# Opening of a hybrid decoder layer on one core: tokens as two tiles, the first norm's gain multiplied as a row, hi/lo split from the banks

## The chip, the core and the metric

One core of a Trainium2 chip runs the whole program. The metric is the device time of one execution in microseconds (us), lower is better. The profile comes from one execution of its own, whose time is given beside its span.

## What is computed

One layer with 256 tokens of width 1024, all in float32: three token mixers, merged by gates, and an expert network of 32 experts of which each token takes four. Only the first step matters here:

```python
def reference(x, mem, positions, norm_mix, w_in, ...):
    h = rms_norm(x, norm_mix[l])          # x / sqrt(mean(x^2) + 1e-6) * norm_mix
    z = h @ w_in[l]                       # one projection, its columns are shared out
    y_a = dilated_mixture_attention(z[..., OFF_AQ:OFF_AK], ...)
    y_b = rwkv7_time_mix(z[..., OFF_R:OFF_CQ], r_mu[l], ...)
    y_c = memory_cross_attention(z[..., OFF_CQ:OFF_GATE], rms_norm(mem, mem_norm[l]), ...)
    ...                                   # gates, w_branch, w_out, residual
    x = x + moe_ffn(rms_norm(x, norm_ffn[l]), router_w[l], router_b[l], ...)
```

## The kernel before

The program is written per engine, and every engine walks through the same list of stages, `ORDER` (line 91). Semaphores alone tie the engines together. PSUM has eight banks that go round: `claim` (line 411) takes the next one, `filled` (348) waits for its content and `drained` (354) for its evacuation.

**Precision.** The projections are done as three matmuls of a reduced-precision float type that together give float32: each operand is split into a high part (a rounded copy, made by ACT) and a low part (the rest, a subtraction on DVE). For the tokens these are `h_hi` and `h_lo` (channels on the partitions, 8 blocks of 128 channels, 256 tokens). The weights come in megabytes of 256 columns or of 512 rows; half a megabyte is a quarter: `w_hi` and `w_lo` hold four quarters. `high_parts` (1394) and `low_parts` (920) split the next quarters as far as the slots allow. In the stage `rz` (480, 994, 1447) PE runs 14 quarters through `channel_quarter` (444), 24 matmuls each (lines 451 to 453), four quarters being split ahead.

**Weights.** SP loads them into three raw slots in the order of `loads` (line 1789 on). The first three megabytes go out at once; from number 3 on SP waits until the quarters of the slot's last occupant have been split (line 1794). Ahead of number 3 it loads `mem` (line 1801). Numbers 0, 1, 2 and 3 carry quarters 0 and 1, 2 and 3, 4 and 5, 6 and 7.

**The opening.** ACT's queue issues the identity, every other one of the vector rows, and the positions (1402 to 1405); SP's issues x, the other rows, then the weights (1746 on). The rows are short vectors (norm gains, biases, 90 rows of 128 values) that PE turns into columns in the stage `vec` (425, 927). In the stage `normx`, ACT squares x and sums it up (1418), then issues constants, head gains and low-rank weights (1421 to 1426); POOL makes the reciprocal root (`root`, 1644); DVE multiplies x by it into `hx` (`scaled`, 963); PE transposes `hx` in four banks (`turn`, 430), token tile by token tile; DVE multiplies each bank by the gain, which by then is a column, into `h32` (`turned`, 969); ACT copies that into `h_hi` (1432), and DVE subtracts into `h_lo` (988). PE waits for all four parts of `h_lo` before `rz` (482). After `normx` each engine splits the first weight quarters. The stage `angle`, between the first and the second part of `rz`, squares `mem` on ACT, makes the rotary angles on DVE and their sines on ACT (934, 1434).

**The end.** After the mixers (up to about 460 us) come the routing and the experts: 402 MB of weights in a ring of eight slots of 2 MB, three matmul stages per expert (lines 812, 849, 872).

## Time and profile before

| | us |
|---|---|
| median of 3 runs (1441.5 to 1441.86) | 1441.69 |
| profiled execution | 1442.26 |
| its span | 1440.5 |
| PE busy in the span | 1305.8 (91%) |
| DVE busy | 501.0 (35%) |
| ACT busy | 286.9 (20%) |
| POOL busy | 70.3 (5%) |
| HBM read | 463.35 MB, 322 GB/s over the span |

The mean granted clock of PE over the span is 0.983 of its full speed. The profiled execution is 0.57 us above the median, and its span leaves 1.8 us of its own time outside. Shares of the span are averages over stages with different limits: what an engine is worth in a stage is read from that stage. In the rows, PE is the matmul, PEld its weight load, DVE the vector engine, ACT the scalar engine, POOL GpSimd, SP the engine that issues most DMAs; a letter q behind an engine's name is its sequencer or queue. "L451" is line 451 of the kernel before. An arrow in square brackets tells how long the engine sat idle before the instruction and what ended that.

### The profile page before, as it was taken

To read this page: it belongs to the slowest core of one execution; us is meant where nothing else is said; L and a number is where in the kernel's file an instruction comes from. 1 tells how busy PE (TensorE), PEld (TensorE's weight loads), DVE (VectorE), ACT (ScalarE), POOL (GpSimd) and SP (SyncE) were. 2 spreads that over 40 slices of the span, in tenths; PEclk is the share of its full clock that TensorE was granted. 3 is DMA by queue.
4 is the path that set the end of the run, shared out by engine and by line. 5 is a ranking of instruction groups with operands and counts; after the bars stand their busy time and mean duration, and the time that the engine had idled before them with its cause. 6 is when DMAs were issued, how large, how long until landed. Compare 5 with 4: busy or idle time off the path is not lost.

```text
span 1440.5 us, 20242 instructions
## 1 busy us (share of the span) xinstructions
PE 1305.8 (91%) x8265; PEld 714.1 (50%) x8265; DVE 501.0 (35%) x899; ACT 286.9 (20%) x585; POOL 70.3 (5%) x115
## 2 busy tenths in 40 slices
PE   5999998989899899999999889889998989888996
PEld 5847887877798443433433333333333333333332
DVE  4575445555753332322322232123221231213212
ACT  4534335433431110100100110001000110001000
POOL 0011123212000000000000000000000000000000
PEclk9999999999999999999999999999999999999998
DMA  9323333313157969999999999999999999999994
GB/s 288 118 81 125 118 119 117 118 60 118 60 175 269 403 277 429 427 427 428 427 429 428 427 429 428 429 428 429 429 427 429 429 429 429 429 429 427 428 429 196
DMA packets 69380, 465.26 MB, mean 323 GB/s; under 512 B 5678, under 2 KB 25864, under 8 KB 44616
## 3 DMA queue, kind: packets, MB, share of 16 engines
q1 hardware_dynamic: 67796, 462.48, 78.6%
q10 hardware_dynamic: 1524, 1.93, 0.5%
q8 instruction: 43, 0.70, 0.2%
q14 instruction: 17, 0.14, 0.0%
HBM read 463.35 MB, written 1.05 MB: 322 GB/s over the span
## 4 chain that ended last, share of the span: by engine, by line
PE 56%; DMA 30%; DVE 10%; issue 2%; ACT 1%; POOL 1%; DVEq 0%; ACTq 0%; SPq 0%; POOLq 0%
DMA ring<-in_exp_w 29%; PE bank L849 16%; PE bank L872 10%; PE bank L553 4%; PE bank L741 3%; PE bank L451 3%; PE bank L452 3%; PE bank L453 3%; PE bank L466 2%; PE bank L468 2%; PE bank L467 2%; PE bank L753 2%; DVE EA L1328 2%; PE bank L824 2%; DVE x L1303 1%
## 5 line engine op out<-in xcount | busy, mean ns | idle before, releaser
L849 PE MATMUL bank<-ring,merged 128*64 128x512 f32 x1536 | 341.5, 594 | 31.6 <-DMA ring<-in_exp_w 31.0
L1303 DVE TENSOR_TENSOR x<-x,bank 128x512 f32<-128x512 f32 x132 | 84.5, 681 | 679.6 <-PE bank L824 679.6
L849 PEld LDWEIGHTS bank<-ring,merged 128*64 128x64 f32 x1536 | 107.9, 137 | 260.2 <-issue 194.4
L872 PE MATMUL bank<-ring,EA 128*64 128x512 f32 x768 | 170.1, 595 | 24.0 <-DVE EA L1342 24.0
L1390 ACT ACTIVATE A<-bank 128x512 f32<-128x512 f32 x90 | 52.4, 598 | 478.0 <-PE bank L849 455.3
L924 DVE TENSOR_TENSOR w_lo<-ring,w_hi 128x1024 fp32r<-128x1024 f32 x78 | 97.0, 1252 | 93.0 <-ACT w_hi L1390 92.8
L872 PEld LDWEIGHTS bank<-ring,EA 128*64 128x64 f32 x768 | 53.5, 137 | 139.3 <-issue 108.5
L1390 ACT ACTIVATE w_hi<-ring 128x1024 fp32r<-128x1024 f32 x78 | 81.9, 1056 | 109.0 <-PE bank L468 67.9
L451 PE MATMUL bank<-h_hi,w_hi 128*128 128x256 f32 x304 | 91.5, 301 | 4.4 <-DVE w_lo L924 4.4
L1390 ACT ACTIVATE EA<-bank 128x512 f32<-128x512 f32 (+1 forms) x75 | 36.6, 492 | 290.5 <-PE bank L872 245.0
L452 PE MATMUL bank<-h_lo,w_hi 128*128 128x256 f32 x304 | 87.1, 287 | 0.0
L453 PE MATMUL bank<-h_hi,w_lo 128*128 128x256 f32 x304 | 87.1, 286 | 0.0
L824 PE MATMUL bank<-EA 64*128 64x512 f32 x264 | 74.5, 641 | 2.1 <-DVE x L1303 1.4
L812 PE MATMUL bank<-EA,xn 128*128 128x128 f32 x544 | 67.9, 279 | 2.0 <-DVE EA L1252 1.2
L812 PEld LDWEIGHTS bank<-EA,xn 128*128 128x128 f32 x544 | 64.9, 196 | 2.3 <-issue 1.3
L849 PE MATMUL bank<-PY,merged 128*64 128x512 f32 x256 | 58.0, 595 | 7.5 <-DMA PY<-in_exp_w 7.5
L466 PE MATMUL bank<-w_hi,h_hi 128*128 128x512 f32 x160 | 63.7, 398 | 0.0
L467 PE MATMUL bank<-w_lo,h_hi 128*128 128x512 f32 x160 | 62.4, 390 | 0.0
L468 PE MATMUL bank<-w_hi,h_lo 128*128 128x512 f32 x160 | 62.3, 390 | 0.0
L451 PEld LDWEIGHTS bank<-h_hi,w_hi 128*128 128x128 f32 x304 | 59.6, 196 | 5.5 <-issue 4.8
L849 PE MATMUL bank<-A,merged 128*64 128x512 f32 x256 | 58.0, 594 | 4.5 <-DMA A<-in_exp_w 4.5
L452 PEld LDWEIGHTS bank<-h_lo,w_hi 128*128 128x128 f32 x304 | 59.6, 196 | 0.5
(253 smaller groups left out, 1359.4 us busy)
## 6 DMA issues: line engine op xcount, KB each, us to landing
ring<-in_exp_w SPq DMA_DIRECT2D x144, 2048.0 KB, 31.8
PY<-in_exp_w SPq DMA_DIRECT2D x24, 2048.0 KB, 32.3
A<-in_exp_w SPq DMA_DIRECT2D x24, 2048.0 KB, 30.8
ring<-in_w_in SPq DMA_DIRECT2D x39, 1024.0 KB, 5.2
ring<-in_w_branch SPq DMA_DIRECT2D x6, 1024.0 KB, 5.4
ring<-in_w_mem_kv SPq DMA_DIRECT2D x4, 1024.0 KB, 5.2
A<-in_w_out SPq DMA_DIRECT2D x1, 2048.0 KB, 8.0
ring<-in_w_out SPq DMA_DIRECT2D x1, 2048.0 KB, 8.5
```

Of the source, the lines that this page charges most:

```text
L451: mm(bank[:, 0:T], hi[:, kc, :], h_hi[:, kc, :], start=(kc == 0), stop=False)
L452: mm(bank[:, 0:T], hi[:, kc, :], h_lo[:, kc, :], start=False, stop=False)
L453: ins = mm(bank[:, 0:T], lo[:, kc, :], h_hi[:, kc, :], start=False, stop=(kc == KC - 1))
L466: mm(bank[:, :], h_hi[:, kc, ts_], hi[:, k, :], start=(kc == 0), stop=False)
L467: mm(bank[:, :], h_hi[:, kc, ts_], lo[:, k, :], start=False, stop=False)
L812: ins = mm(XG[:, kc % 4 * 2 * CAP:(kc % 4 + 1) * 2 * CAP], xn[:, t, kc * P:(kc + 1) * P], G[:, t, :], start=(t == 0), stop=(t == NT - 1))
L824: mm((C0, C1)[half][:, :], GTw[s, t * P:(t + 1) * P], ysb[s, :], start=True, stop=True).then_inc(S("c_filled"), 1)
L849: ins = mm(bank[hs, :], xgT[:, j // 2, kc, j % 2 * CAP:(j % 2 + 1) * CAP], w[:, row * 2 * D + c * W:row * 2 * D + (c + 1) * W], start=(kc ...
L872: ins = mm(YB[hs, :], actT[:, (2 * c + s) * CAP:(2 * c + s + 1) * CAP], w[:, c * D + half * W:c * D + (half + 1) * W], start=(s + c == 0), ...
L924: tt(part_quarter(w_lo, q), raw_quarter(dve, q), part_quarter(w_hi, q).bitcast(F32), ALU.subtract).then_inc(S("w_lo_ready"), 1)
L1303: tt(x[:, t, s], x[:, t, s], (C0, C1)[half][:, :], ALU.add).then_inc(S("c_added"), 1)
L1390: return a.activation(o, i, ACT.Copy)
```

## The change

x is loaded as two transfers, one per token tile, and ACT squares each as it lands. The gain of the first norm is loaded as a row spread over all partitions (`mix_gain`), and DVE multiplies x by the root and by this row in one instruction per tile. PE transposes all tokens of the first four channel blocks, then of the other four. The banks are read twice: ACT copies `h_hi` out of them and DVE subtracts `h_hi` from them into `h_lo`; `h32` is gone. Ahead of that, ACT and DVE split weight quarter 0, and PE waits per four channel blocks inside quarter 0, not for the whole. The stage `vec` stands behind `normx`. ACT's queue issues its rows after the squares, SP's its rows after weight load 0. Positions, constants, head gains and low-rank weights go out on SP's queue after weight load 2. POOL runs two instructions of the root's kind at its start, on constants.

```diff
@@ -88,7 +88,7 @@
 NCONST = sum(c for _, c in CONST.values())
 
 
-ORDER = [("vec", 0), ("normx", 0), ("rz", 0), ("angle", 0), ("rz", 1), ("rz", 2), ("rz", 3), ("normm", 0), ("kk_raw", 0), ("lora", 0),
+ORDER = [("normx", 0), ("vec", 0), ("rz", 0), ("angle", 0), ("rz", 1), ("rz", 2), ("rz", 3), ("normm", 0), ("kk_raw", 0), ("lora", 0),
          ("kk", 0), ("ck", 0), ("bonus", 0), ("tilde", 0), ("cv", 0), ("tok", 0), ("cq", 0), ("ckq_T", 0), ("attn_s", 3), ("L", 0), ("attn_t", 3), ("gates", (2, 0)), ("inv_a", 0), ("gates", (2, 1)), ("inv_a", 1), ("gates", (2, 2)), ("inv_b", 1),
          ("gates", (2, 3)), ("inv_a", 2), ("aq", 0), ("inv_b", 2), ("ak", 0), ("inv_a", 3), ("av", 0), ("inv_b", 3),
          ("attn_s", 0), ("inv_a", 4), ("attn_t", 0), ("inv_b", 4), ("aq", 1), ("inv_a", 5), ("ak", 1), ("inv_b", 5),
@@ -262,9 +262,10 @@
         qT, kT = ch(A1[:, 2, :]), ch(A1[:, 3, :])
         vv, O = A1[:, 4, :].rearrange("p (t n) -> p t n", t=NT), A1[:, 5, :].rearrange("p (t n) -> p t n", t=NT)
         hx = PP[:, 0:2048].rearrange("p (t n) -> p t n", t=NT)
+        mix_gain = PP[:, 2048:3072]
         memx = A1[:, 0:2, :]
         rows = A1[:, 2, 0:P]
-        memT, h32 = merged, merged
+        memT = merged
         sg = [A1[:, 0, 0:T], A1[:, 0, T:2 * T]]
         gp = [A1[:, 1, 0:T], A1[:, 1, T:2 * T]]
 
@@ -291,6 +292,11 @@
             if name[0] in ("r", "g"):
                 return w.rearrange("p (k n) -> p k n", n=256)[:, :, i * P:(i + 1) * P]
             return w[:, i * 1024:(i + 1) * 1024].rearrange("p (k n) -> p k n", n=W)
+
+        def half_of(i):
+
+            half, t = i // 2, i % 2
+            return slice(None), slice(4 * half, 4 * half + 4), slice(t * P, (t + 1) * P)
 
         def to_split(done, upto, stage):
 
@@ -423,7 +429,6 @@
                 ins.then_inc(Filled(kind), 1)
 
             def vec(_):
-                pe.wait_ge(S("ident_landed"), 16)
                 pe.wait_ge(S("rows_landed"), 16 * len(ROWS))
                 done(nc.tensor.transpose(claim("vec")[:, 0:NROWS], rows[0:NROWS, :], ident[0:NROWS, 0:NROWS]), "vec")
 
@@ -441,6 +446,18 @@
                         ins = nc.tensor.transpose(bank[:, j * P:(j + 1) * P], src[:, t, c * P:(c + 1) * P], ident)
                     done(ins, kind)
 
+            def normx(_):
+
+                pe.wait_ge(S("ident_landed"), 16)
+                for half in range(2):
+                    for t in range(NT):
+                        pe.wait_ge(S("h_ready"), t + 1)
+                        bank = claim("hT", t, half)
+                        for j in range(4):
+                            c = 4 * half + j
+                            ins = nc.tensor.transpose(bank[:, j * P:(j + 1) * P], hx[:, t, c * P:(c + 1) * P], ident)
+                        done(ins, "hT")
+
             def channel_quarter(kind, idx, q):
 
 
@@ -448,6 +465,9 @@
                 pe.wait_ge(S("w_lo_ready"), q + 1)
                 hi, lo = part_quarter(w_hi, q), part_quarter(w_lo, q)
                 for kc in range(KC):
+                    if q == 0 and kc % 4 == 0:
+                        for t in range(NT):
+                            drained(pe, "hT", t, kc // 4)
                     mm(bank[:, 0:T], hi[:, kc, :], h_hi[:, kc, :], start=(kc == 0), stop=False)
                     mm(bank[:, 0:T], hi[:, kc, :], h_lo[:, kc, :], start=False, stop=False)
                     ins = mm(bank[:, 0:T], lo[:, kc, :], h_hi[:, kc, :], start=False, stop=(kc == KC - 1))
@@ -478,8 +498,6 @@
             quarters_used = [0]
 
             def rz(i):
-                if i == 0:
-                    pe.wait_ge(S("h_lo_ready"), 4)
                 q = FIRST_QUARTER[("rz", i)]
                 for c in range(quarters("rz", i)):
                     channel_quarter("rz", (4 * i + c,), q + c)
@@ -772,7 +790,7 @@
                     ins = mm(bank[:, 0:E], hnT[:, kc, t * P:(t + 1) * P], rw[:, kc, :], start=(kc == 0), stop=(kc == KC - 1))
                 done(ins, "rl")
 
-            stages = {"vec": vec, "normx": lambda _: turn("hT", hx, "h_ready"), "normm": lambda _: turn("mT", memx, "memn_ready"),
+            stages = {"vec": vec, "normx": normx, "normm": lambda _: turn("mT", memx, "memn_ready"),
                       "rz": rz, "lora": lora, "ckq_T": ckq_T, "ck": ck, "cv": cv, "cq": cq, "kk": kkn, "bonus": bonus, "tok": tok, "L": L,
                       "inv_a": inv, "inv_b": inv_b, "seq": seq, "gn": gn, "gn2": gn2, "av": lambda g: az("av", g),
                       "aq": lambda g: az("aq", g), "ak": lambda g: az("ak", g), "attn_s": attn_s, "attn_t": attn_t,
@@ -978,14 +996,16 @@
                              each(vcol(gain, 4 * half, 4), P), ALU.mult), kind)
 
             def normx(_):
-                scaled("x", x, hx, "h_ready", 0)
-                turned("hT", "norm_mix", h32)
+                dve.wait_ge(S("rstd_ready"), 1)
+                dve.wait_ge(S("gain_landed"), 16)
+                for t in range(NT):
+                    stt(hx[:, t, :], x[:, t, :], rst[:, t:t + 1], mix_gain, ALU.mult, ALU.mult).then_inc(S("h_ready"), 1)
+                low_parts(1)
                 for i in range(4):
-                    t, half = i // 2, i % 2
-                    s = (slice(None), slice(4 * half, 4 * half + 4), slice(t * P, (t + 1) * P))
+                    ps = filled(dve, "hT", i % 2, i // 2)
                     dve.wait_ge(S("h_hi_ready"), i + 1)
-                    drained(dve, "hT", t, half)
-                    tt(h_lo[s], h32[s], h_hi[s].bitcast(F32), ALU.subtract).then_inc(S("h_lo_ready"), 1)
+                    drain(tt(h_lo[half_of(i)], ps[:, :].rearrange("p (a b) -> p a b", b=P), h_hi[half_of(i)].bitcast(F32),
+                             ALU.subtract), "hT")
 
             def normm(_):
                 scaled("mem", memx, memx, "memn_ready", 2)
@@ -1244,7 +1264,7 @@
                     low_parts(q + (n if st in ("cq", "aq", "ak", "av") else 1) + QUARTERS - 1)
                 if st in stages:
                     stages[st](arg)
-                if not n and st != "vec":
+                if not n and st not in ("vec", "normx"):
                     low_parts(q + QUARTERS - 1)
 
             def one_hot(e):
@@ -1400,9 +1420,6 @@
                     copy(part_quarter(w_hi, q), src).then_inc(S("w_hi_ready"), 1)
 
             act.dma_start(ident, A["consts"][:, 0:P]).then_inc(S("ident_landed"), 16)
-            for name in list(ROWS)[0::2]:
-                act.dma_start(row_tile(name), row_source(name)).then_inc(S("rows_landed"), 16)
-            act.dma_start(posi[:, :], A["positions"].rearrange("o (t p) -> p (o t)", p=P), allow_slow_non_contiguous=True).then_inc(S("pos_landed"), 16)
 
             def squares(name, i, n, src, junk, wait=True):
 
@@ -1416,20 +1433,16 @@
                 pass
 
             def normx(_):
-                act.wait_ge(S("x_landed"), 16)
-                squares("x", 0, NT, lambda t: x[:, t, :], lambda t: A1[:, 3 + t, :])
-                act.dma_start(const[:, P:NCONST], A["consts"][:, P:NCONST]).then_inc(S("const_landed"), 16)
-                for i, name in enumerate(("a_q_gain", "a_k_gain", "c_q_gain", "c_k_gain")):
-                    act.dma_start(gains[:, i, :], A[name].to_broadcast([P, HD])).then_inc(S("gains_landed"), 16)
-                act.dma_start(w2a[0:64, :], A["r_w2"][0]).then_inc(S("lora_landed"), 16)
-                act.dma_start(w2a[64:128, :], A["r_a2"][0]).then_inc(S("lora_landed"), 16)
-                act.dma_start(g2w, A["r_g2"][0]).then_inc(S("lora_landed"), 16)
-
+                for t in range(NT):
+                    act.wait_ge(S(f"x_landed{t}"), 16)
+                    ins = a.activation(A1[:, 3 + t, :], x[:, t, :], ACT.Square, accum_out=ssq[:, t:t + 1])
+                ins.then_inc(S("squares_ready"), 1)
+                for name in list(ROWS)[0::2]:
+                    act.dma_start(row_tile(name), row_source(name)).then_inc(S("rows_landed"), 16)
+                high_parts(1)
                 for i in range(4):
-                    t, half = i // 2, i % 2
-                    s = (slice(None), slice(4 * half, 4 * half + 4), slice(t * P, (t + 1) * P))
-                    drained(act, "hT", t, half)
-                    copy(h_hi[s], h32[s]).then_inc(S("h_hi_ready"), 1)
+                    ps = filled(act, "hT", i % 2, i // 2)
+                    copy(h_hi[half_of(i)], ps[:, :].rearrange("p (a b) -> p a b", b=P)).then_inc(S("h_hi_ready"), 1)
 
             def angle(_):
                 act.wait_ge(S("mem_landed"), 16)
@@ -1587,7 +1600,7 @@
                     high_parts(q + (n if st in ("cq", "aq", "ak", "av") else 1) + QUARTERS - 1)
                 if st in stages:
                     stages[st](arg)
-                if not n and st != "vec":
+                if not n and st not in ("vec", "normx"):
                     high_parts(q + QUARTERS - 1)
             for t in range(NT):
                 for half in range(2):
@@ -1639,6 +1652,10 @@
             g = nc.gpsimd
             g.memset(negh[:, :], -0.5).then_inc(S("pool_const"), 1)
             pool.wait_ge(S("pool_const"), 1)
+            g.tensor_scalar(rotb[:, 0, 0, 0:NT], negh[:, 0:NT], 1.0 / D, 1.0, ALU.mult, ALU.add).then_inc(S("pool_const"), 1)
+            pool.wait_ge(S("pool_const"), 2)
+            g.tensor_tensor(rotb[:, 1, 0, 0:NT], rotb[:, 0, 0, 0:NT], negh[:, 0:NT], ALU.pow).then_inc(S("pool_const"), 1)
+            pool.wait_ge(S("pool_const"), 3)
             norm_no = [0]
 
             def root(col, n, width):
@@ -1743,9 +1760,9 @@
 
         @block.sync
         def _(sp):
-            sp.dma_start(x[:, :, :], A["x"].rearrange("o (t p) n -> p (o t) n", p=P)).then_inc(S("x_landed"), 16)
-            for name in list(ROWS)[1::2]:
-                sp.dma_start(row_tile(name), row_source(name)).then_inc(S("rows_landed"), 16)
+            for t in range(NT):
+                sp.dma_start(x[:, t, :], A["x"].rearrange("o (t p) n -> p (o t) n", p=P)[:, t, :]).then_inc(S(f"x_landed{t}"), 16)
+            sp.dma_start(mix_gain, A["norm_mix"].to_broadcast([P, D])).then_inc(S("gain_landed"), 16)
             w_in, w_b, w_o, w_kv = A["w_in"][0], A["w_branch"][0], A["w_out"][0], A["w_mem_kv"][0]
 
             def source(kind, i, h):
@@ -1797,6 +1814,9 @@
                     else:
                         filled(sp, {"mk": "ck", "mv": "cv"}[old[0]], NT - 1)
                 occupant[slot] = name
+                if n == 1:
+                    for row in list(ROWS)[1::2]:
+                        sp.dma_start(row_tile(row), row_source(row)).then_inc(S("rows_landed"), 16)
                 if n == 3:
                     sp.dma_start(memx, A["mem"].rearrange("o (t p) n -> p (o t) n", p=P)).then_inc(S("mem_landed"), 16)
                 if n == len(loads) - 1:
@@ -1804,6 +1824,14 @@
                 src = source(*name)
                 dst = raw_slots[slot].rearrange("p (k n) -> p k n", n=src.shape[1])
                 sp.dma_start(dst, src.rearrange("(k p) n -> p k n", p=P)).then_inc(S(f"raw_landed{slot}"), 16)
+                if n == 2:
+                    sp.dma_start(posi[:, :], A["positions"].rearrange("o (t p) -> p (o t)", p=P), allow_slow_non_contiguous=True).then_inc(S("pos_landed"), 16)
+                    sp.dma_start(const[:, P:NCONST], A["consts"][:, P:NCONST]).then_inc(S("const_landed"), 16)
+                    for i, gain in enumerate(("a_q_gain", "a_k_gain", "c_q_gain", "c_k_gain")):
+                        sp.dma_start(gains[:, i, :], A[gain].to_broadcast([P, HD])).then_inc(S("gains_landed"), 16)
+                    sp.dma_start(w2a[0:64, :], A["r_w2"][0]).then_inc(S("lora_landed"), 16)
+                    sp.dma_start(w2a[64:128, :], A["r_a2"][0]).then_inc(S("lora_landed"), 16)
+                    sp.dma_start(g2w, A["r_g2"][0]).then_inc(S("lora_landed"), 16)
             load_wo(1)
 
             sp.wait_ge(S("zero_ready"), 1)
```

## Rows read from the trace of the kernel before

**Rows 1.** The chain that ended last, its end: start us, us, what.

```profile
1375.27 34.80 DMA ring<-in_exp_w
```

**Rows 2.** Windows: us, busy PE, PEld, DVE, ACT, POOL; granted clock, DMA share, GB/s.

```profile
504.00:506.00 2.00, 1.85 (x9) 1.88 (x10) 1.72 (x12) 0.00 (x0) 0.00 (x0) 0.50 0.02 8
506.00:508.00 2.00, 1.64 (x9) 1.45 (x8) 0.82 (x5) 0.00 (x0) 0.38 (x1) 0.69 0.00 0
560.00:1400.00 840.00, 769.99 (x3806) 297.45 (x3804) 210.28 (x409) 81.96 (x146) 0.00 (x0) 1.00 1.01 428
```

**Rows 3.** The chain that ended last, its first 28 us.

```profile
0.72 5.53 DMA x<-in_x
...
8.52 1.47 issue
...
11.84 3.69 PE bank L441 x16
...
19.92 0.55 PE bank L451
20.48 0.21 PE bank L452
...
27.00 0.12 PE bank L453
```

**Rows 4.** ACT's timeline: start, us, instruction, idle before and its releaser.

```profile
6.28 1.06 ACT L1412 ACTIVATE A<-x 128x1024 f32<-128x1024 f32 x1 [0.81 <-DMA x<-in_x]
...
13.71 0.63 ACT L1390 ACTIVATE h_hi<-merged 128x512 fp32r<-128x512 f32 x1 [5.25 <-DVE merged L976]
```

**Rows 5.** POOL's timeline, the first and the second root.

```profile
9.99 0.18 POOL L1649 TENSOR_SCALAR ssq<-ssq 128x2 f32<-128x2 f32 x1 [9.15 <-issue]
...
36.99 0.19 POOL L1649 TENSOR_SCALAR ssq<-ssq 128x2 f32<-128x2 f32 x1 [26.00 <-ACT A L1412]
```

**Rows 6.** DVE's timeline of the opening.

```profile
11.03 1.42 DVE L967 TENSOR_SCALAR PY<-x,rst 128x1024 f32<-128x1024 f32 x2 [1.39 <-POOL rst L1651]
...
16.16 2.49 DVE L988 TENSOR_TENSOR h_lo<-merged,h_hi 128x512 fp32r<-128x512 f32 x4
18.56 4.62 DVE L924 TENSOR_TENSOR w_lo<-ring,w_hi 128x1024 fp32r<-128x1024 f32 x4
```

**Rows 7.** Line 1266, the last norm's product; durations min/median/max in ns.

```profile
L1266 DVE SCALAR_TENSOR_TENSOR xn<-x,rst,EA x4: 743/747/747, 495.7 to 497.7; 128x512 f32<-128x512 f32 x4
```

**Rows 8.** DMA issues at 3.6 us, weight load 0: us to landing last.

```profile
ring<-in_w_in SPq DMA_DIRECT2D x1, 1024.0 KB, 7.2
```

**Rows 9.** Waits of PE up to 30 us: total, times, longest.

```profile
PE bank L428 <- DMA A<-in_mem_norm: 8.6, 1, 8.6
```

**Rows 10.** DMA issues of the whole span, the last one on ACT's queue.

```profile
EA<-in_r_g ACTq DMA_DIRECT2D x1, 256.0 KB, 11.3
```

**Rows 11.** The window in which PE's clock rose, columns as in rows 2.

```profile
25.00:26.00 1.00, 1.00 (x6) 1.00 (x6) 0.00 (x0) 0.52 (x2) 0.00 (x0) 0.53 1.00 365
```

**Rows 12.** DMA queues q1 (SP), q10 (ACT), 0 to 29 us: packets, MB, share.

```profile
DMA packets 6580, 8.52 MB, mean 294 GB/s; under 512 B 590, under 2 KB 5684, under 8 KB 6452
...
q1 hardware_dynamic: 5056, 6.59, 71.5%
q10 hardware_dynamic: 1524, 1.93, 22.9%
```

**Rows 13.** DMA issues at 21.35 us, weight load 3.

```profile
ring<-in_w_in SPq DMA_DIRECT2D x1, 1024.0 KB, 7.7
```

**Rows 14.** ACT's timeline around the angles.

```profile
31.85 1.05 ACT L1390 ACTIVATE w_hi<-ring 128x1024 fp32r<-128x1024 f32 x1
...
43.00 0.47 ACT L1454 ACTIVATE ring<-bank,omm 128x256 f32<-128x256 f32 x1 [0.57 <-PE bank L453]
```

**Rows 15.** DVE's timeline around the angles.

```profile
34.94 0.48 DVE L1003 SCALAR_TENSOR_TENSOR ring<-bank,vecT,ring 128x255 f32<-128x255 f32 x1 [0.78 <-ACT ring L1454]
...
39.84 1.23 DVE L924 TENSOR_TENSOR w_lo<-ring,w_hi 128x1024 fp32r<-128x1024 f32 x1 [1.60 <-ACT w_hi L1390]
```

## The prediction

> **What bounds the kernel now.** I read the chain of work that ended last from its end to its start, then the windows, the opening of every engine, and the DMA queues. The end first: in the expert stage the chain waits 34.80 us at a time for expert weights, the same step twelve times from 733 us on [rows 1]; from 560 to 1400 us the DMA engines are busy throughout, at 428 GB/s [rows 2]. So the last 900 us go at the speed of HBM, and nothing in the change touches them. But from 504 to 508 us the DMA engines stand nearly idle (8 and 0 GB/s) while PE and DVE do the routing [rows 2]: the ring is full and waits for the first expert's matmuls to free a slot. The start of the long stream is therefore set by compute, and compute by everything in front of it. A microsecond saved at the very front is a microsecond at the end, unless something on the way absorbs it.
>
> The front itself: the opening chain [rows 3] runs from the load of x (5.53 us) over the squares, an unexplained 1.47 us before POOL, the reciprocal root, DVE, sixteen transposes (3.69 us), down to the first projection matmul at 19.92 us. That chain is what the change rebuilds. From 20 us on, PE is busy without a break through the projections.
>
> **The change, part by part.** I build a new opening from the durations of before.
>
> *x in two tiles, ACT's queue emptied.* x as a whole was seen at 6.25, and the first square, 1.06 us, had stood 0.81 us waiting for it [rows 3, 4]; that ACT's queue loses seven DMA issues ahead of the squares saves nothing, since ACT was waiting for x anyway. With two transfers in one queue the second tile should be seen at 6.25 still and the first 1.2 us sooner (512 KB at 428 GB/s [rows 2]), at 5.0. The two squares of before took from 6.28 to POOL's release at 8.52, 1.12 each with the read of the sum; with the first done by 6.2, the second ends at 7.4 to 7.5: 1.0 gained.
>
> *POOL.* POOL's wait was over at 8.52 and its first TENSOR_SCALAR began only at 9.99; the trace puts that down to no releaser ("issue"), while the same instruction at 36.99 followed ACT's square as its releaser [rows 3, 5]. I read the 1.47 us as a cost of first use, which the two warm-up instructions pay while x is loading. Bounds: 0 gained if it is not that, 1.47 if it is; I take 1.4, as the row at 36.99 is the same instruction. From POOL's start to DVE's it took 1.04 us (9.99 to 11.03 [rows 5, 6]), so DVE may start at 8.65 instead of 11.03.
>
> *Gain as a row.* Two TENSOR_SCALAR of 1.42 together [rows 6] become two SCALAR_TENSOR_TENSOR over 128x1024. The nearest row is the same operation on 128x512 at 747 ns [rows 7], started 0.67 apart; so 1.2 to 1.35 each, first tile ready at 9.9, second at 11.1. In return four multiplications out of the banks go, each of which stood between a transpose and the split. The gain vector itself comes as a 512 KB transfer ahead of the weights; behind 1 MB of x it lands near 8, just in time. A late gain costs one for one.
>
> *Split from the banks, weight quarter 0 ahead.* Of before, ACT made h_hi at 13.71 (0.63), DVE h_lo at 16.16 (2.49 for four) and then the weight quarters at 18.56, one w_lo about 1.2 (4.62 for four) [rows 4, 6]. The weights of quarter 0, issued at 3.62, were there 7.2 later, at 10.8 [rows 8]; behind two halves of x and the gain, but no longer behind the small rows, I put them at 10.2 to 11. ACT then makes w_hi of quarter 0 by 12, DVE w_lo by 12.3 to 13.2, and after that the h_lo of the first channel half (two of 0.65): 13.6 to 14.5. PE meanwhile transposes from 9.95 to 13.75 at the 0.23 each of before (3.69 for sixteen [rows 3]), then the vector rows (0.4), and starts the projection at about 14.4. The second channel half is wanted 2.5 us after that and is ready by 15.1. Start: 19.92 - 14.4 = **5.5 us earlier**.
>
> *Rows behind.* The vector transpose moves behind the norm, but PE meets its wait before the projection. The last row of before was issued at 3.4 and let PE go at 8.55 [rows 9], 5 us. The rows on ACT's queue now go out after the squares were taken, about 6.1 to 8.4, so land near 13.3: hidden by the transposes, with 0.5 us to spare. Bound above: the last transfer of that queue took 11.3 us behind a full megabyte [rows 10]; then 19.7. I take 13.3, because ACT's queue now has no such megabyte. The rows on SP's queue follow weight load 0 and land near 11. Behind this wait stand all of PE's projections, and on DVE the w_lo of quarters 1 to 3, which follow `vec`.
>
> *Clock.* PE's granted clock was 0.53 from 25 to 26 us, so it left the lower level, 1.2 GHz, at 25.95 [rows 11]; a projection matmul took 0.21 before and 0.12 after [rows 3]. That is 6 us after the matmuls began, and those stood behind 4.4 us of idle. At the router it left it at 507.2, 3 us after PE took up work at 504 [rows 2]. With transposes running almost into the matmuls, the rise may come up to 6 us sooner relative to them: 0 to 2.6 us more (6 x 0.09/0.21).
>
> *What is late next.* A front that is 5.5 to 8 us earlier meets its transfers. In the first 29 us the two hardware queues fill 71.5 + 22.9 = 94.4% of 16 DMA engines [rows 12]: from 2 us on they are simply full. The constants, head gains and low-rank weights move from ACT's queue to SP's, but they still precede mem and the seventh megabyte, weight load 3, which was issued at 21.35 and landed 7.7 later, at 29.05 [rows 13]. The change adds 512 KB ahead of it (1.2 us at 428 GB/s, 1.8 at this stretch's 294 [rows 12]) and closes the gap of half to one us in which SP waited for quarter 1: it lands at 29.45, say 28.3 to 30.5. Load 3 carries quarters 6 and 7. Between w_hi of quarter 6 (31.85) and the end of w_lo of quarter 7 (39.84 + 1.23 = 41.07) lie mem's squares, the angles, a table load and the sines, 9.22 us, of which 0.78 was a wait for PE that falls away [rows 14, 15]. That chain now starts with the landing: 29.45 + 8.45 + 0.1 = 38.0. PE began quarter 7 at 42.98, when the evacuation of quarter 6 was released [rows 14]. So quarter 7 can start 42.98 - 38.0 = **5.0 us earlier and no more**, whatever the opening gives (5.5, and up to 2.6 from the clock). Quarters 8 and on follow on DVE at 1.7 us each (1.23 + 0.48 [rows 15]) against PE's 2.88 (24 x 0.12), and everything behind is chained to PE.
>
> **Sum.** 5.0 us from the profiled execution's 1442.26 gives 1437.3; the runs' median is 1441.69, so **1436.7**.
>
> **The rivals.**
> A. *The transfers are faster than I think* (load 3 at 27.5 to 28.3, the rates of one queue instead of two), and the whole opening counts: 5.5 + up to 2.6, time 1433.6 to 1436. For it: the expert stage moves 428 GB/s. Against: the packets of this stretch are smaller and the engines were full at 294 GB/s [rows 12]. On its clock part: the trace has rises 3 and 6 us after work began, so it leaves that open. The Trainium skill, "TensorE: Matmul & The Clock Gate", Part 1, says that the default is half rate and that activity releases it; by that the transposes count, and the rise would come early in quarter 0.
> B. *POOL's lag or the rows stay.* Without the warm-up's effect (-1.4) and with rows at 16, the projection starts at 16.5 to 17.6, 2.3 to 3.4 earlier: 1438.3 to 1439.4.
> C. *A stall ahead of quarter 7 lets the clock fall.* PE, ahead by 6 to 8, waits 1 to 3 us; half rate for 3 to 6 us costs 1.3 to 2.6 of the 5: 1438 to 1439.3.
> D. *Slower.* The rows on ACT's queue land as late as that queue's last transfer did (11.3 us behind an issue at 8.4: 19.7). PE then sits in front of the projection until 20.2, DVE's w_lo 1 to 3 follow, and mem is asked for later. It decides from 19.5 on, and costs what it is late: 1442 at 19.7, over 1444.6 if the rows need 14 us.
> E. *The change doesn't do what it says*: w_hi of quarter 0 stands in ACT's queue ahead of h_hi, so a load 0 that lands at 13 undoes the split from the banks and starts PE at 16.7: 1438.5. It goes with B.
>
> **How the numbers follow.** Forecast 0.50 (1435.5 to 1437.9), A 0.20, B and E 0.14, C 0.12, D 0.04. The range goes from A's far end to B's, 1433.6 to 1439.4, and leaves out D and what of B and C lies beyond. About 0.2% (2.9 us, below 1438.8) is what a measurement can tell from no change here. Faster: forecast and A whole, under half of B, E and C: 0.80. Slower: D's far part and what I overlook, 0.04. Within: 0.16.
>
> **What would show it.** Right: POOL's root within 0.2 us of the squares; transposes from about 10; the first projection matmul at 14 to 15; PE idle just before quarter 7, or ACT's w_hi of quarter 6 waiting for load 3; the expert stage unchanged in length and 5 us earlier. Wrong: rows as PE's last wait before the projection, a first matmul after 17, no idle of PE up to 60 us with a gain of 7 or more, or an opening that is 5 earlier and an expert stage that is not.

## The result, and the profile after

The changed kernel takes 1440.11 us (median of 20 runs, 1436.96 to 1443.21), beside 1442.97 for the kernel before in the same runs (1439.68 to 1446.22). The ratio is 0.9982, with an interval of 0.9976 to 0.9989: 1.6 to 3.5 us faster, 2.6 in the middle. The forecast was 5.0. The profiled execution took 1438.8 us, its span 1437.0 (3.5 shorter than before).

The end of the program did as foreseen: the chain of waits has the same 34.81 us per step, and the long window still moves 428 GB/s [rows 1, 2]. What was won in the first 63 us (2.83 us in the table below) arrives at the end, as far as the times resolve it. The opening is where the forecast went wrong. The chain of work that ended last, of the kernel after (start us, us, what):

```profile
0.90 11.30 issue
...
12.19 0.18 POOL rotb L1655
12.46 0.75 POOL rotb L1657
13.29 0.20 POOL ssq L1666
13.56 0.71 POOL rst L1668
14.29 1.29 DVE PY L1002
...
17.98 0.61 ACT h_hi L1410
18.68 0.70 DVE h_lo L1007
...
19.52 0.36 PE bank L471
19.99 0.12 PE bank L473
...
1372.17 34.81 DMA ring<-in_exp_w
```

Where [rows 3] began with x, this chain begins with POOL: 11.3 us of "issue", then the warm-up pair, then the root. x no longer stands in it. POOL's and ACT's timelines, kernel after (in brackets, idle time before and what ended it):

```profile
0.73 0.11 POOL L1653 MEMSET negh<- 128x16 f32 x1 [0.29 <-POOLq L1918]
12.19 0.18 POOL L1655 TENSOR_SCALAR rotb<-negh 128x2 f32<-128x2 f32 x1 [11.35 <-issue]
```

```profile
4.58 1.06 ACT L1438 ACTIVATE A<-x 128x1024 f32<-128x1024 f32 x1 [2.11 <-DMA x<-in_x]
...
6.83 0.19 ACT L1438 ACTIVATION_READ_ACCUMULATOR A<-x 128x1 f32 x1
...
11.64 1.06 ACT L1410 ACTIVATE w_hi<-ring 128x1024 fp32r<-128x1024 f32 x1 [4.63 <-DMA ring<-in_w_in]
...
22.73 0.47 ACT L1467 ACTIVATE ring<-bank,omm 128x256 f32<-128x256 f32 x1
...
30.62 1.06 ACT L1410 ACTIVATE w_hi<-ring 128x1024 fp32r<-128x1024 f32 x1 [1.50 <-DMA ring<-in_w_in]
...
43.05 0.47 ACT L1467 ACTIVATE ring<-bank,omm 128x256 f32<-128x256 f32 x1 [1.40 <-PE bank L473]
```

The squares are done at 7.0, 1.5 us ahead of before, and their result lies unused for 6 us until POOL's root begins at 13.29. The warm-up's first instruction waits for a MEMSET that ends at 0.84 and runs 11.35 us later. From DVE's first product to the first projection matmul the kernel before took 8.89 us (11.03 to 19.92 [rows 3, 6]), the one after 5.23 (14.29 to 19.52): the rebuilt part works, and POOL takes it back. The start is 0.40 us earlier, not 5.5. Yet quarter 0 is evacuated at 22.73 instead of 25.48, 2.75 us earlier; 2.35 of these come from PE's pace, 0.12 from one matmul to the next where it was 0.21 [rows 3]. In this profile PE's pace thus is most of the lead, and the earlier start is 0.40 of it.

For the experiments, one table by start times from ACT's and DVE's timelines, in us against the kernel before (minus is earlier): the evacuations of projection quarters 0, 7 and 13 (line 1454 of before: 25.48, 45.88, 63.15) and the last norm's product (495.73 [rows 7]).

| kernel | POOL's first arithmetic | quarter 0 | quarter 7 | quarter 13 | last norm |
|---|---|---|---|---|---|
| before | 9.99 | 0 | 0 | 0 | 0 |
| after | 12.19 | -2.75 | -2.83 | -2.83 | -3.73 |
| e1_no_warm | 11.67 | -3.24 | -3.55 | -3.54 | -5.67 |
| e13, the same timed | 11.72 | -3.55 | -3.86 | -3.85 | -3.20 |
| e2_before_warm | 9.98 | +0.70 | +0.40 | +0.40 | -0.66 |
| e10_before_gain | 10.05 | -0.82 | -1.13 | -1.12 | +0.67 |
| e9_no_weights | 11.21 | +2.11 | +5.96 | +5.97 | +7.38 |
| e3_light_dma | 11.59 | -1.36 | +6.55 | +6.56 | +7.6 |
| e11_rows_first | 11.54 | -3.71 | -4.02 | -4.01 | -3.33 |
| e12_x_whole | 10.90 | -4.55 | -4.29 | -4.29 | -4.24 |
| e14_vec_first | 10.29 | -5.08 | -3.52 | -3.51 | -4.01 |
| e8_clock | 10.21 | -2.13 | -2.44 | -2.43 | -0.35 |
| e4_act_root | none | -6.76 | -1.61 | -1.35 | -1.86 |
| e6_reorder | none | -5.20 | -5.51 | -5.50 | -3.76 |

Two profiles of one kernel (e1, e13) stand 2.5 us apart at the last norm after 0.3 at quarter 13. So what a kernel gains or loses by 1 to 2 us between 63 and 496 us in one profile is not put down to its edit here. e1 and e13 are also the only repeat of POOL's start, 11.67 and 11.72; each other start is that of one profile.

### The profile page after: what moved, and what is told of

It reads as the page before. It is cut to its first block, busy times and chain, and to the rows that moved or that the text cites. A ratio compares the mean times of both kernels' runs of the same rounds, so it can differ in the third digit from the quotient of the medians.

```text
span 1437.0 us, 20244 instructions
## 1 busy us (share of the span) xinstructions
PE 1302.6 (91%) x8265; PEld 710.7 (49%) x8265; DVE 498.4 (35%) x895; ACT 286.8 (20%) x585; POOL 72.4 (5%) x117
## 4 chain that ended last, share of the span: by engine, by line
PE 56%; DMA 30%; DVE 10%; issue 2%; ACT 1%; POOL 1%; DVEq 0%; SPq 0%; POOLq 0%; ACTq 0%
DMA ring<-in_exp_w 29%; PE bank L867 16%; PE bank L890 10%; PE bank L571 4%; PE bank L759 3%; PE bank L471 3%; PE bank L472 3%; PE bank L473 3%; PE bank L486 2%; PE bank L488 2%; PE bank L487 2%; PE bank L771 2%; DVE EA L1348 2%; PE bank L842 2%; DVE x L1323 1%
```

## The experiments: why POOL starts late

The theory after the result: POOL can't run arithmetic before some 10 to 12 us, whoever asks, and the warm-up then only lengthens its queue. The rival is the forecast's: a first use has a price, paid when it is asked for.

**e1_no_warm**: the kernel after without the pair.

```diff
-            g.tensor_scalar(rotb[:, 0, 0, 0:NT], negh[:, 0:NT], 1.0 / D, 1.0, ALU.mult, ALU.add)...
-            pool.wait_ge(S("pool_const"), 2)
-            g.tensor_tensor(rotb[:, 1, 0, 0:NT], rotb[:, 0, 0, 0:NT], negh[:, 0:NT], ALU.pow)...
-            pool.wait_ge(S("pool_const"), 3)
```

> The changed kernel without POOL's two warm-up instructions. Theory T1 (POOL can't run its first arithmetic instruction before some 10 to 12 us after the start, whenever it is asked to): the root's TENSOR_SCALAR still begins between 11 and 12.2 us although the squares end at 7.0, now as POOL's first, so DVE starts its product 1.1 us earlier than the 14.29 of the changed kernel, at about 13.2. Theory T2 (a price of first use of 1.5 us, paid from the moment the instruction is released): the root begins at 7.0 + 1.5 = 8.5 and DVE at 9.6.

POOL's timeline of e1:

```profile
11.67 0.18 POOL L1662 TENSOR_SCALAR ssq<-ssq 128x2 f32<-128x2 f32 x1 [10.83 <-issue]
```

The squares ended at 7.05, and the root ran 4.6 us later. A lag of 1.47 after the release would have put it at 8.5. DVE starts at 12.71 instead of 14.29 (13.2 was expected; POOL itself was ready 0.5 earlier than in the changed kernel).

**e2_before_warm**: the kernel before with the same four lines added (+ for -).

> The kernel before with the two warm-up instructions at POOL's start and nothing else. T1: the warm-up's TENSOR_SCALAR begins at about 10, like the root of before (9.99), the root 1.1 later, the first projection matmul at about 21.0 instead of 19.92. T2: the warm-up is over by 4, the root begins at 8.6, the first projection matmul at about 18.5.

POOL's timeline of e2:

```profile
9.98 0.18 POOL L1642 TENSOR_SCALAR rotb<-negh 128x2 f32<-128x2 f32 x1 [9.14 <-issue]
...
11.07 0.19 POOL L1653 TENSOR_SCALAR ssq<-ssq 128x2 f32<-128x2 f32 x1
```

The warm-up, free to run from 0.84 on, runs at 9.98, where the root of before ran, and pushes the root to 11.07. So [rows 5] showed no lag after the squares: POOL became ready at 10.0, and the squares happened to end 1.47 us ahead of that. The price of first use is refuted. The Trainium skill, "GPSIMD Engine Reference", 2.1 Instruction dispatch, has a load of code of about 6 us at the first call of a freshly loaded kernel, with no instruction shown for it. A silent wait is seen here too, but it ends at the same time whether POOL is asked at 0.84 (e2) or at 8.52 (before), so by these runs it does not begin with the call.

That left the question why the changed kernel is ready 1.7 to 2.2 us later than before. Six runs went to it, each with one candidate, e14 with several. e9, e11, e12 and e14 are without the warm-up.

**e3_light_dma** and **e9_no_weights**: transfers in flight? SP waits for `h_ready` ahead of weight load 1 (e3) or of all weights (e9).

```diff
                 if n == 1:
+                    sp.wait_ge(S("h_ready"), 1)
```

```diff
             occupant = {}
+            sp.wait_ge(S("h_ready"), 1)
             for n, (name, (q, slot, _)) in enumerate(loads.items()):
```

> The changed kernel, but SP holds back everything from weight load 1 on until DVE has multiplied the first token tile; up to then only x, the gain, weight load 0, the identity and ACT's rows are moved. If POOL's late start comes from transfers that compete (T1a), its first instruction begins clearly before the 12.19 of the changed kernel, at 10 or earlier, and the DMA engines are idle by then. If it is a fixed time after the start (T1b), it stays at 12 +- 0.3. Under T2 nothing moves. The later stages lose what the weights lose, some 5 us or more; the time isn't what is looked at.

> The changed kernel without the warm-up, and SP holds back every weight and all that follows until DVE has multiplied the first token tile: only x, the gain, the identity and ACT's rows are moved before that. T1a (POOL's late start is lengthened by transfers in flight): it begins at 10 or earlier, as the DMA engines are done by 8 to 9. T1b (it isn't): 11.6 to 12.2, as in the changed kernel. The time rises by several us, as the weights come late; it isn't what is looked at.

POOL's timeline of e9, and two of its windows (columns as in rows 2):

```profile
11.21 0.18 POOL L1662 TENSOR_SCALAR ssq<-ssq 128x2 f32<-128x2 f32 x1 [10.38 <-issue]
```

```profile
7.00:8.00 1.00, 0.00 (x0) 0.00 (x0) 0.00 (x0) 0.10 (x2) 0.00 (x0) 1.00 0.04 10
8.00:9.00 1.00, 0.00 (x0) 0.00 (x0) 0.00 (x0) 0.00 (x0) 0.00 (x0) 1.00 0.03 8
```

From 7 us on e9's DMA engines are idle (shares 0.04 and 0.03), and POOL is still not ready before 11.2, against 11.67 and 11.72 in e1 and e13. In e3, which keeps the warm-up, it is ready at 11.59 against 12.19. Both starts lie between the two values expected, nearer to the one without an effect: the traffic held back is worth some 0.5 us (e9) or 0.6 (e3), not 2. In both, x and the gain still move before 7 us. Both kernels hold their weights back and took 1449.98 and 1450.35 us, so only their openings are read.

**e10_before_gain**: the new 512 KB gain transfer, put behind x in the kernel before.

```diff
+            sp.dma_start(PP[:, 2048:3072], A["norm_mix"].to_broadcast([P, D])).then_inc(S("gain_landed"), 16)
```

> The kernel before with the 512 KB transfer of the spread gain added behind x, used by nobody. T1a or the gain's transfer as the cause: POOL's root begins at 11 to 12.2 instead of 9.99, and the first projection matmul is as much later. If it is something else of the change (x in two, ACT's queue empty, the order of the issues): 9.9 to 10.2. The weights land 1.2 us later in either case.

POOL's first root in e10 begins at 10.05: not the gain.

**e11_rows_first**: ACT's rows go out ahead of the squares, as before.

```diff
             act.dma_start(ident, A["consts"][:, 0:P]).then_inc(S("ident_landed"), 16)
+            for name in list(ROWS)[0::2]:
+                act.dma_start(row_tile(name), row_source(name)).then_inc(S("rows_landed"), 16)
...
```

> The changed kernel without the warm-up, and ACT's rows issued straight behind the identity, as in the kernel before; ACT's table load then stands behind them, at about 3.6 instead of 1.2. Why does POOL's first arithmetic come at 10.0 in four runs of the old opening and at 11.2 to 12.2 in four of the new one? Theory R (the early table load, or ACT's empty queue, delays POOL): 9.9 to 10.3 here. Rival: 11.2 to 12.2, and it is something else.

It begins at 11.54: not ACT's rows.

**e12_x_whole**: x comes in one transfer, as before.

```diff
...
-            for t in range(NT):
-                sp.dma_start(x[:, t, :], ...).then_inc(S(f"x_landed{t}"), 16)
+            sp.dma_start(x[:, :, :], A["x"].rearrange("o (t p) n -> p (o t) n", p=P)).then_inc(S("x_landed0"), 16)
```

> The changed kernel without the warm-up, x in one transfer as in the kernel before. Theory X (the two transfers of x delay POOL): POOL's first arithmetic at 9.9 to 10.3. Rival: 11.2 to 12.2. The squares end at 8.5 instead of 7.0, which alone moves nothing, as POOL isn't ready by then.

It begins at 10.90, between the two values expected: by this one profile x in two pieces is worth 0.8 us of the 1.7. The squares end at 8.64 instead of 7.05.

**e14_vec_first**: all rows straight behind x and the identity, and the stage `vec` ahead of `normx` again.

```diff
-ORDER = [("normx", 0), ("vec", 0), ("rz", 0), ...
+ORDER = [("vec", 0), ("normx", 0), ("rz", 0), ...
...
                 sp.dma_start(x[:, t, :], ...).then_inc(S(f"x_landed{t}"), 16)
+            for row in list(ROWS)[1::2]:
+                sp.dma_start(row_tile(row), row_source(row)).then_inc(S("rows_landed"), 16)
             sp.dma_start(mix_gain, A["norm_mix"].to_broadcast([P, D])).then_inc(S("gain_landed"), 16)
...
```

> The changed kernel without the warm-up, with all vector rows issued straight behind x and the identity and the stage vec back in front of normx, so that PE and DVE do their small work on the rows at 8.5 to 10 as in the kernel before; x stays in two transfers, the gain a row, the split from the banks. Theory V (what PE and DVE do at 9 us goes with POOL's readiness): POOL's first arithmetic at 9.9 to 10.3. Rival: 10.9 to 12.2, and what sets it stays open.

POOL's timeline of e14:

```profile
10.29 0.18 POOL L1663 TENSOR_SCALAR ssq<-ssq 128x2 f32<-128x2 f32 x1 [9.45 <-issue]
```

10.29, as foreseen. In the table all four kernels that have the rows and `vec` first and no weights ahead of them (before, e2, e8, e10) lie at 9.98 to 10.21, e14 at 10.29, all others at 10.9 to 12.2. e14 moved the early work of PE and DVE, the place of ACT's rows (not enough alone, e11), and that of SP's rows ahead of gain and weights; no run has one of them alone but e11. e10 speaks against the early work, though. Its rows land late, behind the gain, and DVE's timeline begins so:

```profile
10.19 0.25 DVE L929 COPY vecT<-bank 128x90 f32<-128x90 f32 x1 [10.19 <-PE bank L428]
```

That is after POOL's root at 10.05, and PE's transpose ahead of it began only at 9.77. So DVE's work on the rows can't be what makes POOL ready, and PE's hardly. The place of the rows ahead of the weights is the candidate that is left, and it is not shown by a run of its own. Nor do the runs say why POOL is not ready before 10 us at all.

**e13_no_warm_timed** is e1 again, with times.

> The kernel of e1 (the changed kernel without the warm-up), timed. By its opening it is 0.5 to 1.1 us ahead of the changed kernel, so 0.9970 to 0.9978 of the kernel before, where the changed one is 0.9982; its single time of 1436.48 stood 2 us lower, which I take to be the later stages' clock and not the opening. If the ratio comes out at 0.996 or below, the opening is worth more at the end than it is at 63 us.

0.9982, interval 0.9970 to 0.9994, the same ratio as the changed kernel's and above the 0.9970 to 0.9978 expected. In the opening of the two profiles the warm-up costs 0.7 to 1.0 us at quarter 13, which these times can't resolve. It costs 1.5 to 1.6 us at the first projection matmul (19.52 against 17.94 in e1 and 17.99 in e13). The difference goes with PE's pace: in e1 the matmuls go at 0.21 until 20.4 and in e13 until 19.6, in the changed kernel at 0.12 almost from the first on.

## The experiments: the clock and the transfers

**e8_clock**: the kernel before, and PE does 24 transposes of the identity into an unused bank where it otherwise waits for `h_lo`. Nothing else is moved.

```diff
                 if i == 0:
+                    for _ in range(24):
+                        nc.tensor.transpose(banks[7][:, 0:P], ident, ident)
                     pe.wait_ge(S("h_lo_ready"), 4)
```

> The kernel before with 24 transposes of the identity into a bank that nobody uses yet, between the norm's transposes and PE's wait for the tokens' low parts, so that PE works through the 4.4 us in which it stood idle. Theory K (of the 2.8 us that the change gained, 2.4 come from PE's clock, which is up when the projection begins): the projection begins at 19.9 to 21 as before, its matmuls take 0.12 instead of 0.21, quarter 0 ends 1 to 2.5 us earlier than 25.48, and the time falls by as much. Rival (the gain is the earlier start): quarter 0 ends at 25.5 or later.

PE's timeline of e8:

```profile
12.05 3.68 PE L441 MATMUL bank<-const,PY 128*128 128x128 f32 x16 [3.15 <-DVE PY L969]
15.52 2.88 PE L483 MATMUL bank<-const 128*128 128x128 f32 x24
20.14 0.35 PE L451 MATMUL bank<-h_hi,w_hi 128*128 128x256 f32 x1 [1.74 <-DVE w_lo L926]
```

The norm's sixteen transposes take 0.23 each, the added ones 0.12: the clock has risen by 15.5. In the kernel before, PE stands idle from 15.5 to 19.92, and the granted clock of its last microsecond is 0.56 (columns as in rows 2):

```profile
19.00:20.00 1.00, 0.08 (x1) 0.11 (x1) 1.00 (x2) 1.00 (x2) 0.00 (x0) 0.56 1.10 249
```

So it fell to half at about 19.1, just ahead of the projection. In e8 PE works on until 18.4. Its projection starts 0.2 us later than before, but at 0.12 a matmul, and quarter 0 ends 2.13 earlier, quarter 13 2.43 earlier. A kernel with the old opening and a busy PE thus has nearly all that the change gains at 63 us (2.83). The ratio is 0.9990 (0.9981 to 0.9999), and 2 us of the lead were gone at the last norm in its profile.

**e4_act_root**: the kernel after without the warm-up and with the first root taken off POOL. DVE scales the sum, ACT takes the square root (its table loaded by a dummy at the start), DVE the reciprocal; ACT's rows go out behind the dummy.

```diff
+                dve.wait_ge(S("squares_ready"), 1)
+                ts(ssq[:, 0:NT], ssq[:, 0:NT], 1.0 / D, EPS, ALU.mult, ALU.add).then_inc(S("mean_ready"), 1)
                 dve.wait_ge(S("rstd_ready"), 1)
+                link(v.reciprocal(rst[:, 0:NT], rst[:, 0:NT]))
...
+                act.wait_ge(S("mean_ready"), 1)
+                a.activation(rst[:, 0:NT], ssq[:, 0:NT], ACT.Sqrt).then_inc(S("rstd_ready"), 1)
...
```

> The changed kernel with the first norm's reciprocal root off POOL: DVE scales the sums, ACT takes the square root (its table loaded by a dummy root at the start), DVE the reciprocal; POOL's warm-up is gone, and ACT's rows go out behind the dummy root. T1 and T2 both: DVE's product starts at about 8.2 instead of 14.29, transposes from 9.5, the first projection matmul at 14.2 to 15, 4.5 to 5 us earlier than in the changed kernel, if nothing else of the forecast fails. Then load 3 is asked for at about 17 and is there at 28 to 30, and quarter 7 starts 8.5 us behind that at 36.5 to 38.5 at the earliest (40.1 in the changed kernel). Time: 1.5 to 3.5 us below the changed kernel by the bound of load 3, up to 5 below if that bound isn't there.

DVE's timeline of e4:

```profile
7.52 0.17 DVE L1002 RECIPROCAL rst<-rst 128x2 f32<-128x2 f32 x1 [0.27 <-ACT rst L1448]
8.75 2.48 DVE L1005 SCALAR_TENSOR_TENSOR PY<-x,rst,PY 128x1024 f32<-128x1024 f32 x2 [1.07 <-DMA PY<-in_norm_mix]
...
37.40 1.23 DVE L942 TENSOR_TENSOR w_lo<-ring,w_hi 128x1024 fp32r<-128x1024 f32 x1 [1.60 <-ACT w_hi L1413]
```

ACT's:

```profile
18.72 0.47 ACT L1474 ACTIVATE ring<-bank,omm 128x256 f32<-128x256 f32 x1 [1.03 <-PE bank L473]
...
30.26 1.06 ACT L1413 ACTIVATE w_hi<-ring 128x1024 fp32r<-128x1024 f32 x1 [5.37 <-DMA ring<-in_w_in]
...
44.27 0.47 ACT L1474 ACTIVATE ring<-bank,omm 128x256 f32<-128x256 f32 x1 [2.98 <-PE bank L473]
```

Waits of PE from 12 to 70 us (in total, times, longest):

```profile
PE bank L471 <- DVE w_lo L942: 2.9, 1, 2.9
```

Windows (columns as in rows 2):

```profile
36.00:37.00 1.00, 0.00 (x0) 0.00 (x0) 0.00 (x0) 1.00 (x5) 0.00 (x0) 1.00 0.00 0
...
38.00:39.00 1.00, 0.23 (x1) 0.26 (x2) 1.00 (x3) 1.00 (x3) 0.00 (x0) 0.50 0.00 0
...
44.00:45.00 1.00, 1.00 (x8) 1.00 (x7) 0.16 (x1) 0.73 (x2) 0.00 (x0) 0.64 1.01 379
```

This is the opening that the forecast had drawn: DVE starts at 8.75 (8.65 foreseen), now held by the gain's transfer, the projection at 15.51 (14.4 foreseen; ACT takes load 0 only at 11.85, and PE waits 1.3 us for `h_lo`), and quarter 0 ends 6.76 earlier. And then the forecast's limit comes: load 3, asked for at 18.72 behind mem, takes 11.5 us and lands at 30.2; the last `w_lo` of the chain ends at 38.63, 8.4 behind it; PE waits 2.9 us ahead of quarter 7. There the granted clock falls to half, and it is back only within 44 to 45 us. 1.61 of the 6.76 are left at quarter 7. The ratio is 0.9986 (0.9977 to 0.9995): 0.7 to 3.3 us below the kernel before, no better than the changed kernel, where 1.5 to 3.5 us below the changed kernel had been expected.

**e6_reorder**: e4, with mem and the constants asked for ahead of load 3 without a wait for its slot, and head gains and low-rank weights behind load 3.

```diff
-                if n == 3:
-                    sp.dma_start(memx, ...).then_inc(S("mem_landed"), 16)
...
                     sp.dma_start(posi[:, :], ...).then_inc(S("pos_landed"), 16)
+                    sp.dma_start(memx, ...).then_inc(S("mem_landed"), 16)
                     sp.dma_start(const[:, P:NCONST], ...).then_inc(S("const_landed"), 16)
+                if n == 3:
                     for i, gain in enumerate(("a_q_gain", "a_k_gain", "c_q_gain", "c_k_gain")):
```

> The kernel of e4 (root off POOL) with mem and the constants ahead of weight load 3 and without waiting for its slot, and head gains and low-rank weights behind load 3. Theory L (what absorbed e4's opening, 6.76 us early at the end of quarter 0 and 1.61 at the end of quarter 7, is load 3, which landed at 30.2): load 3 is there by 24, ACT's w_hi of quarter 6 doesn't wait for a transfer, PE has no stall up to 60 us, quarter 7 ends 6.3 to 7 us earlier than in the kernel before, and the time falls by 6 to 8 us. Rival C' (the stall is the chain of the angles itself): quarter 7 ends no more than 3 us earlier though load 3 is early.

ACT's timeline of e6:

```profile
20.28 0.47 ACT L1474 ACTIVATE ring<-bank,omm 128x256 f32<-128x256 f32 x1 [2.66 <-PE bank L473]
...
27.07 1.06 ACT L1413 ACTIVATE w_hi<-ring 128x1024 fp32r<-128x1024 f32 x1 [0.63 <-DMA ring<-in_w_in]
...
40.37 0.47 ACT L1474 ACTIVATE ring<-bank,omm 128x256 f32<-128x256 f32 x1 [1.46 <-PE bank L473]
```

Load 3 lands at 27.0 instead of 30.2, later than the 24 expected but early enough: PE doesn't stall in the projections, and quarters 7 and 13 end 5.5 us earlier (6.3 to 7 expected). The ratio is **0.9952 (0.9939 to 0.9966)**, 4.9 to 8.8 us, median 1436.86. That is the best kernel of this study, and its interval doesn't touch the changed kernel's. Its opening agrees with e4's to 0.1 us up to the first projection matmul (15.44 and 15.51), and still its quarter 0 ends 1.56 later: in e4 the matmuls go at 0.12 from the first on, in e6 at 0.21 until 19.0. The Trainium skill, "TensorE: Matmul & The Clock Gate", Part 1, says that the number of matmuls at the lower clock varies between runs of the same kernel. Two profiles of one kernel agree: the pace rose at 20.4 in e1 and at 19.6 in e13, whose projections begin 0.05 us apart.

## Why the prediction was wrong, step by step

- *x in two tiles*: held, a little better. The squares end at 7.0, 7.4 to 7.5 were foreseen.
- *POOL*: **this step failed.** "I read the 1.47 us as a cost of first use, which the two warm-up instructions pay while x is loading." DVE was to start at 8.65 and started at 14.29, 5.64 late. The row was an idle stretch that ended when POOL became ready (e2: 9.98 with or without a request), not one that began with the request. [rows 5] could have warned of it: all 9.15 us ahead of the root stand there as "issue". The bounds, 0 to 1.47 gained, left out a loss. The step lost twice: POOL is ready 2.2 us later in this kernel (1.6 to 1.7 without the warm-up, in e1, e13 and e11), and the warm-up pair stands 1.1 us ahead of the root.
- *Gain as a row*: two products in 2.48, 1.24 each (1.2 to 1.35 foreseen). It lands in time in the changed kernel; in e4 it is what DVE waits for (1.07).
- *Split from the banks, weight quarter 0 ahead*: 5.23 from DVE's first product to the projection, 5.75 foreseen. Load 0 is taken by ACT at 11.64, somewhat behind the 10.2 to 11 of the forecast, and costs nothing here (in e4 it costs 1.3, the mechanism of rival E).
- *Rows behind*: PE doesn't wait for them; rivals D and E did not happen in the changed kernel.
- *Clock*: 0 to 2.6 foreseen as an extra, left out of the sum. It gave 2.35 in the profile, most of the gain that there is, with the pace up within the transposes, as the clock part of rival A had it. That it nearly filled its range is luck: with the same order of work on PE, e1, e13, e11 and e12 begin the projection at 17.2 to 18.0, and the pace rises only at 18.5 to 20.4. Whether all 20 timed runs had it is not known.
- *What is late next*: load 3 was put at 28.3 to 30.5, and landed at 30.6, just outside. But it didn't bind, as a front only 2.8 us earlier doesn't reach it: quarter 7's `w_lo` ends at 38.98, PE begins that quarter about 40.1 and never stalls for it. The chain of 8.45 behind the landing was 8.4. Where the opening did come early, the limit came: in e14, 5.08 early at quarter 0, load 3 lands at 30.7, the last `w_lo` of the chain ends at 39.06, again 8.4 behind it, and PE waits 1.6 us for it; in e4 the chain behind the landing is 8.4 again, the landing 0.8 later than the 29.45 of the forecast, with rival C's loss of clock on top. So the 5.0 would hardly have come even with DVE started on time: quarter 7 is 3.5 us earlier in e14 and 1.6 in e4, and e4 as a whole gains 0.7 to 3.3 us. One premise was off: from 2 us on the DMA engines are not "simply full".

SP's timeline and the windows of the kernel after:

```profile
22.56 0.39 SPq L1821 DMA_DIRECT2D A<-in_mem  x1
22.99 5.86 SPq L1826 DMA_DIRECT2D ring<-in_w_in  x3
```

```profile
22.00:23.00 1.00, 1.00 (x9) 0.84 (x8) 1.00 (x2) 1.00 (x2) 0.00 (x0) 1.00 0.26 90
560.00:1400.00 840.00, 769.31 (x3806) 297.08 (x3804) 209.49 (x405) 82.00 (x146) 0.00 (x0) 1.00 1.01 428
```

From 22 to 23 us they are busy for 0.26 of the time, because mem stands in SP's queue behind a wait for load 3's slot, which comes free later than before (22.56 against 20.94). e6 shows what that order is worth.

Of the rivals, B (POOL's lag stays) came nearest in kind; it put the first matmul at 17.6 at the latest, and its cause was still a lag that the request sets off. The forecast's range, 1433.6 to 1439.4, ends 0.7 below the median. The kernel before ran 1.3 us slower beside it than in the runs that the forecast started from; but the gain of 5.0 lies outside the interval of 1.6 to 3.5 on any base.

## What to carry to other kernels

An idle stretch marked "issue" ahead of an engine's first real work tells when it ended, not what began it: ask what the row would be if the request had come earlier, and bound the step below nothing too, since work put ahead of a busy or unready engine lengthens the path. An opening that starts earlier is worth what the first transfer behind a slot allows, so the order of the loads belongs to the same change (e4 and e6 differ in that alone, 0.9986 and 0.9952). And a stretch of matmuls right behind a pause is to be priced at both paces of PE: here that was 2.35 of the 2.75 us won at quarter 0, and it can differ between two profiles of one kernel (e1 and e13, 0.8 us).

## What the runs showed of the hardware

POOL ran MEMSETs from 0.24 us on, but in none of the kernels its first arithmetic before 9.98; in twelve profiles with work for it that came at 9.98 to 12.19, whether asked for at 0.84 or at 8.5. PE's clock came back only 6 us or so after the stall of 2.9 us in e4, while in e8 a pause of 1.74 us behind the transposes left it up; there it had risen while PE ran nothing but transposes (0.23 each, then 0.12). The column of the granted clock reads 1.00 in the opening of e6, where the matmuls go at 0.21 until 19.0 and at 0.12 after, so in an opening the pace of the matmuls has to be read beside it.
